# Query projection of an expert layer: place of two 1 MB transfers in the weight stream, order of the squares, place of the first weight split

**Profile.** One profiled execution on the slowest core, in us unless ns is written; L12 is line 12 of the kernel. 1 busy time (PEld: TensorE's weight loads), 2 busy tenths in 40 slices (PEclk: granted clock), 3 DMA queues, 4 the chain that ended last, 5 costly groups with the idle time before them and its releaser, 6 DMA issues.

```text
span 2289.1 us, 42965 instructions
## 1 busy us (share of the span) xinstructions
PE 2204.7 (96%) x15644; PEld 2039.0 (89%) x15644; DVE 1612.2 (70%) x2891; ACT 1193.7 (52%) x1739; POOL 317.8 (14%) x220
## 2 busy tenths in 40 slices
PE   7988999999998999999999999999999999999999
PEld 6886899999997788888899998789999999768999
DVE  6796469999859755555687654667667666866764
ACT  5455257777777655555544443634444434764443
POOL 5685100000007300000011000010000001231000
PEclk9999999999999999999999999889999999999999
DMA  5432545656553266656655653135565555304665
GB/s 164 142 103 83 172 152 186 184 186 185 184 179 109 85 190 185 190 187 190 201 185 173 178 167 119 54 102 174 173 182 178 173 174 185 111 19 133 186 180 180
DMA packets 107976, 359.57 MB, mean 157 GB/s; under 512 B 12992, under 2 KB 21568, under 8 KB 107760
## 3 DMA queue, kind: packets, MB, share of 16 engines
q1 hardware_dynamic: 105792, 354.04, 50.1%
q10 hardware_dynamic: 2096, 4.36, 0.5%
HBM read 356.22 MB, written 6.46 MB: 158 GB/s over the span
## 4 chain that ended last, share of the span: by engine, by line
PE 86%; DVE 7%; ACT 2%; POOL 2%; issue 1%; DMA 1%; SPq 0%; ACTq 0%; DVEq 0%; POOLq 0%
PE ps L547 20%; PE ps L549 19%; PE ps L548 19%; PE ps L853 15%; PE ps L785 3%; DVE big L1651 2%; DVE hot_keys L1642 1%; PE ps L1183 1%; DVE ring_lo L438 1%; POOL ring_lo L438 1%; POOL slot_t L2541 1%; ACT w_hi L432 1%; PE ps L1122 0%; POOL big L2560 0%; PE ps L918 0%
## 5 line engine op out<-in xcount | busy, mean ns | idle before, releaser
L432 ACT ACTIVATE w_hi<-ring 128x1024 fp32r<-128x1024 f32 x640 | 675.8, 1057 | 463.1 <-DMA ring<-in_ffn_in_dram 145.8
L438 DVE TENSOR_TENSOR ring_lo<-ring,w_hi 128x1024 fp32r<-128x1024 f32 x600 | 750.7, 1252 | 234.8 <-ACT w_hi L432 230.4
L547 PE MATMUL ps<-hw_hi,w_hi 128*128 128x272 f32 (+1 forms) x3104 | 895.5, 288 | 20.7 <-DVE h L1308 4.6
L549 PE MATMUL ps<-hw_hi,ring_lo 128*128 128x272 f32 (+1 forms) x3104 | 889.7, 287 | 0.0
L548 PE MATMUL ps<-hw_lo,w_hi 128*128 128x272 f32 (+1 forms) x3104 | 888.0, 286 | 0.0
L547 PEld LDWEIGHTS ps<-hw_hi,w_hi 128*128 128x128 f32 x3104 | 590.2, 190 | 33.8 <-issue 10.5
L549 PEld LDWEIGHTS ps<-hw_hi,ring_lo 128*128 128x128 f32 x3104 | 590.3, 190 | 0.0
L548 PEld LDWEIGHTS ps<-hw_lo,w_hi 128*128 128x128 f32 x3104 | 588.7, 190 | 0.3
L853 PE MATMUL ps<-w_hi,hid_parts 128*128 128x512 f32 x1024 | 280.8, 396 | 2.3 <-DVE hid_parts L1670 2.3
L853 PEld LDWEIGHTS ps<-w_hi,hid_parts 128*128 128x128 f32 x1024 | 193.6, 189 | 47.7 <-issue 2.5
L547 PE MATMUL ps<-gated_hi,w_hi 128*128 128x272 f32 (+1 forms) x704 | 201.7, 287 | 3.7 <-DVE big L1737 3.7
(11 more groups left out here) (440 smaller groups left out, 2576.7 us busy)
## 6 DMA issues: line engine op xcount, KB each, us to landing
ring<-in_ffn_in_dram SPq DMA_DIRECT2D x176, 512.0 KB, 3.6
ring<-in_down_dram SPq DMA_DIRECT2D x128, 512.0 KB, 3.6
ring<-in_up_dram SPq DMA_DIRECT2D x128, 512.0 KB, 3.6
ring<-in_ffn_out_dram SPq DMA_DIRECT2D x96, 512.0 KB, 3.8
ring<-in_a_in_dram SPq DMA_DIRECT2D x24, 512.0 KB, 3.6
ring<-in_xbc_dram SPq DMA_DIRECT2D x16, 512.0 KB, 3.6
ring<-in_conf_dram SPq DMA_DIRECT2D x16, 512.0 KB, 3.6
ring<-in_mix_out_dram SPq DMA_DIRECT2D x16, 512.0 KB, 3.6
```

What stands on the lines that cost most here:

```text
L432: nc.scalar.activation(w_hi[:, u % RING, :], ring[:, u % RING, :], ACT.Copy).then_inc(hi_done, 1)
L438: eng.tensor_tensor(ring_lo[:, u % RING, :], ring[:, u % RING, :], w_hi[:, u % RING, :].bitcast(F32), ALU.subtract).then_inc(split_done, 1)
L547: nc.tensor.matmul(bank_out, w_hi[:, b, w], hi(k0 + k), start=start and k == 0, stop=False)
L549: last = nc.tensor.matmul(bank_out, ring_lo[:, b, w], hi(k0 + k), start=False, stop=stop and k == m - 1)
```

**Timings so far.**

- median of 3 runs: 2286.92 us (2282.11, 2286.92, 2305.58)
- the profiled execution: time, span: 2290.97 us, 2289.1 us
- TensorE, VectorE, ScalarE, GpSimd busy: 96%, 70%, 52%, 14%
- TensorE on the chain that ended last: 86%
- 240 to 270 us: TensorE busy, granted clock: 28.11 us, 1.00
- 270 to 280 us: TensorE busy, granted clock, DMA share: 10.00 us, 0.83, 0.82
- 280 to 290 us: TensorE busy, granted clock, DMA share: 7.63 us, 1.00, 0.59
- 290 to 300 us: TensorE busy, granted clock, DMA share: 10.00 us, 1.00, 0.64
- GpSimd's sum of the squares (7 additions): from 266.26 us, 7.55 us long

**Task.**

```python
h = h + jnp.concatenate([y_ssd, y_conf], axis=-1) @ w_out[l]
h = h + peer_ffn(rmsnorm(h, norm_ffn_w[l]), peer_w_query[l], peer_sub_keys_1[l],
                 peer_sub_keys_2[l], peer_w_down[l], peer_w_up[l])
...
def peer_ffn(x, w_query, sub_keys_1, sub_keys_2, w_down, w_up):
    q = (xt @ w_query).reshape(t, PEER_HEADS, PEER_DKEY)      # 1024 -> 2048
    q1, q2 = jnp.split(q, 2, axis=-1)
    s1 = jnp.einsum("thd,hkd->thk", q1, sub_keys_1).astype(jnp.float32)
    s2 = jnp.einsum("thd,hkd->thk", q2, sub_keys_2).astype(jnp.float32)
    v1, i1 = lax.top_k(s1, PEER_TOPK)
    v2, i2 = lax.top_k(s2, PEER_TOPK)
...
```

**Patch.** In SyncE's program the keys are sent after two rounds of four query units (not one), and the store of `h` after three. In VectorE's program the `low` of the first query unit stands behind the `gain` of the seventh tile, not between addition and `gain` of the eighth. ScalarE squares each tile as soon as its addition is done, with the `high` of the first two query units behind the sixth and the seventh square; before, both came ahead of all eight squares.

```diff
@@ sync engine
-            stream("query", 0, 1)
+            stream("query", 0, 2)
             sp.wait_ge(hw_ready, 8 * NORM["peer"] + 8)
             sp.dma_start(keys_t.rearrange("p k c -> p (k c)"), a["keys"]).then_inc(keys_loaded, 16)
+            stream("query", 2, 3)
             sp.wait_ge(acc_free, OUT0["mix_out"] + KD)
             sp.dma_start(h_spill, h[:, :, META:T]).then_inc(h_spilled, 16)
-            stream("query", 1)
+            stream("query", 3)
             stream("down")
@@ vector engine, add_halves
                     V_.tensor_tensor(h[:, j, c0:T], ps[:, (0, 1, 2, 5)[j % 4], (j // 4) * SEQ:(j // 4 + 1) * SEQ],
                                      h[:, j, c0:T], ALU.add).then_inc(acc_free, 1)
-                    if j == KD - 1:
-                        low("query", 0)
                     dve.wait_ge(acc_free, OUT0[name] + j + 1)
                     gain(base, j, c0)
+                    if j == KD - 2:
+                        low("query", 0)
@@ scalar engine
-            high("query", 0)
-            high("query", 1)
-            squares("peer", META, acc_free, OUT0["mix_out"])
+            for k in range(KD):
+                act.wait_ge(acc_free, OUT0["mix_out"] + k + 1)
+                A_(sq[:, k, META:T], h[:, k, META:T], ACT.Square).then_inc(sq_ready, 1)
+                if 5 <= k < 7:
+                    high("query", k - 5)
```

**Effect.** The edit hardly moved the run time (-0.19%).

Over 20 runs each the kernel took 2293.42 us before and 2287.82 us after; the ratio of the kernels is put at 0.9981, with a 95% interval of 0.9972 to 0.9990. That is 4.4 us less (0.0019 of 2293.42), between 2.3 and 6.4 us; the two medians themselves differ by 5.6 us, inside that interval.

A forecast was written before the change was run, and what follows sets the result against it. The prediction took TensorE to bound this stretch, without idle time after its two gaps, so savings should reach the end. Its terms, 1.4 + 2.0 + 0.6 = 4.0 us, gave 2283 us, range 2277 to 2291.

The forecast's parts named there:

- The base: Whole kernel's time before the change: median of three runs, 2286.92 us, from which the saving was subtracted to give 2283 us.
- The first gap: After the output projection, before the first query matmul: with the first weight split sooner, only the addition is awaited; 1.4 us saved.
- The clock: First query unit, at lowered clock (0.83), some 1.7 us longer than 2.86; a smaller gap may avoid that; 0.6 us counted.
- The stop at the fifth query unit: TensorE gap of 2.5 us at the fifth query unit, its load behind keys and spill; about 2.0 us saved.
- slack of 2.5 us: At the query units: delay a load can take before TensorE waits, 5.0 - 2.5 = 2.5 us.
- the load behind the store: Query unit load issued behind the spill of `h`: may leave a TensorE gap of 0.5 us.
- The sum of the parts: Whole kernel: 1.4 + 2.0 + 0.6 = 4.0 us saved, or 0.17%.
- The strongest way to the other side: Later rounds: keys and spill each stop TensorE 2.5 us, against 3.9 saved; 1 us slower, 2288 us.

**Why the saving was foreseen in size, but neither its base nor the clock's part.**

The main cause of the measured 4.4 us: TensorE, which bounds this kernel (96% busy), runs the stretch from the output projection's last matmul to the first score matmul in 47.3 us; in two traces of the kernel before it took 52.0 and 50.7 us. The saving in the stretch, 3.5 to 4.8 us, agrees with the 4.4 us of the whole time, so what was saved there reached the end, as the prediction had it. The head of the stretch, up to the matmul of the mean of the squares, fell from 6.3 to 3.45 us; the tail behind it, from 45.7 and 44.4 to 43.8 us. The head was held by two things, the late first split with a lowered clock behind it on TensorE's side and GpSimd's sum of the squares; the tail was held by the load of the fifth query unit, which stood behind the keys and the store of `h` in the queue. In single traces of the changed kernel with one part altered, the stretch was 51.4 us with the squares put back, 53.3 us with keys and store sent together one round later, and 47.8 us with the first split put back; of the kernel before it was 51.1 us with only the transfers spread and 51.7 us with only the order on VectorE and ScalarE changed. So the gain needs early squares and separated transfers at the same time; the split's place adds 0.5 us (47.8 against 47.3).

- **The base: the step that failed.** The forecast was 4.0 us of saving taken from a median of three runs, 2286.92 us, hence 2283.0 us. Over twenty runs the same kernel has a median of 2293.42 us (2292.15 and 2292.69 us in two later sets of 19 and 13 runs), and the changed one 2287.82 us, 4.8 us above the forecast though inside its range of 2277 to 2291. The three runs lay between 2282.11 and 2305.58 us, a spread nearly six times the forecast saving; measured from the twenty-run median, 2283.0 us would have been 10.4 us of gain, against the measured 4.4 us (5.6 us between the medians). The absolute time was forecast no better than three scattered runs allow.

- **The first gap, ahead of the first query matmul, forecast to give 1.4 us: right as a reading, wrong as a price of its own.** It did shrink from 1.87 to 0.5 us. But in the changed kernel with the squares put back, late again, and the split sooner, the head was 6.6 us (6.3 before): TensorE reached the mean and idled 2.97 us for GpSimd's sum. With the squares early, the split's place was worth 1.15 us (head 4.60 without it, 3.45 with it). The prediction named the squares as what keeps the sooner start from being lost, and that was right; but it priced them at nothing, while the head had two paths of nearly the same length. Before, GpSimd's sum ended 5.8 us after the last output projection matmul and the first query unit 6.3 us after it. Shortening the unit's side alone could give about 0.5 us, as long as the sum ends at 5.8 us (an estimate from this trace; the sum ended at 6.5 and 7.3 us in the two traces with late squares and spread transfers); both sides together gave 2.9 us. Early squares without the sooner split gave 1.7 us (6.3 to 4.6), in an execution whose first unit ran at full clock.

- **The clock, forecast at 0.6 us: the term of the sum that was mis-sized.** The prediction read the first query unit as 1.7 us longer than the usual 2.86 and counted a third of that; the rows give 1.6 us. The unit took 4.44 us before, in both traces, with a granted clock of 0.83 in the 10 us stretch, and 2.95 us at 1.00 after: the whole 1.5 us came back. Without early squares that is no gain either. With only the transfers spread, the unit ran at full clock and the wait for the sum took 2.57 us instead; the head was 7.3 us.

- **The stop at the fifth query unit, whose load took 8.6 us behind keys and store, forecast to give 2.0 us: right in this pair of traces (1.9 us in the tail).** With only the transfers spread the tail was 43.7 us too, but a longer head took that back. The stop is worth about what the load takes beyond 6 us: loads of 7.30, 8.62, 9.66 and 9.88 us stopped TensorE for 1.0, 2.4, 3.4 and 4.0 us, and the one of 6.21 us behind the store alone for 0.2 us. The prediction's slack of 2.5 us over a usual 3.6 us says the same, and it gave 0.5 us to the load behind the store. What it didn't see is that the kernel before varies here, 2.4 us in one trace and 1.0 in another. In the Trainium skill, page "DMA: Bandwidth & Descriptors", section "Queues, rings and completion order", descriptors are consumed in ring order on each of the DMA engines; the 9.66 and 9.88 us of loads issued behind 2 MB, against a median of 3.7 us in the same traces, agree.

- **The sum of the parts: it holds for the whole change only.** The prediction put a price on each part and added them. Measured against the mean stretch of before (51.4 us), the transfers alone gave 0.3 us, the engines alone lost 0.3 us, and both gave 4.1 us; each is one trace, and the two traces of before differ by 1.3 us. The whole times agree: the ratios of the halves, 1.0002 (0.9985 to 1.0019) and 1.0015 (0.9999 to 1.0030), would add up to 1.0017, between 0.9994 and 1.0040 (an estimate from these intervals), and the full change measured 0.9981 (0.9972 to 0.9990). Two couplings do that. Changing the engines alone moves the issue of the fifth unit's load from 6.65 to 3.75 us after the projection's end, while the 2 MB are still ahead of it: its stop grows from 2.4 to 3.4 us and a lowered clock behind it costs another 1.5 us. Changing the transfers alone leaves the head to GpSimd's sum. The forecast of 4.0 us came near because it was made for all parts together. That it lies so near 4.4 us is partly luck: in the first pair of traces its three terms measured 1.4, 1.5 and 1.9 us, 4.8 us in all, and the stretch of before varies by more than the difference.

- **The strongest way to the other side,** a stop of 2.5 us behind the keys and another behind the store, for 1 us more in all, did not come: TensorE never stopped behind the keys, and 0.2 us behind the store. With both transfers ahead of one later load a stop did come, of 4.0 us.

What stays open: why the head was 7.3 us, and not 6.3, with only the transfers changed. GpSimd's sum began 0.5 us later and took 8.57 instead of 7.55 us there; in both kernels that had the first two weight halves (`high`) ahead of the squares and SyncE's loop of two rounds, the second unit's `high` was 0.4 to 0.5 us later than before. That this comes from the longer loop was not tried. In the whole time the order of the engines alone is told apart from the full change (its interval begins at 0.9999, the other ends at 0.9990), the transfers alone and the full change with the split put back (0.9988, 0.9974 to 1.0002) are not quite; the split into parts rests on single traces.

**What to carry to other kernels.**

Where an engine meets two inputs that come from different paths, price the end of each path, not the wait that is seen: a gap may be closed by one change and reopened by the other path 0.5 us later. Large side transfers in the queue of a weight stream go one at a time with a whole round of loads between them; what a load may take before it stops the matmuls (here 6 us, a ring of four units less the splits) can be read off one trace. And a forecast in absolute time needs a base of many runs: for a change of 0.2%, three runs spread over 1% are no base.

**What the runs showed of the hardware.**

VectorE and GpSimd slow each other on work in SBUF. While GpSimd summed squares in a row, the two halves of the eighth tile's `gain` took 0.82 and 0.97 us, as the timeline of VectorE in the second trace of the kernel before has them:

```profile
272.63 0.82 DVE L1266 TENSOR_SCALAR hw_hi<-h,vec 128x256 fp32r<-128x256 f32 x1
273.49 0.97 DVE L1267 SCALAR_TENSOR_TENSOR hw_lo<-h,vec,hw_hi 128x256 fp32r<-128x256 f32 x1
```

In the kernel after, with the squares spread, the same two took:

```profile
270.87 0.35 DVE L1267 TENSOR_SCALAR hw_hi<-h,vec 128x256 fp32r<-128x256 f32 x1
271.25 0.48 DVE L1268 SCALAR_TENSOR_TENSOR hw_lo<-h,vec,hw_hi 128x256 fp32r<-128x256 f32 x1
```

The changed kernel with the first split put back shows both in one execution: the first half of `gain`, begun during an addition, takes 0.82 us, and the second, begun after the addition's end at 270.73, takes 0.48 us.

```profile
269.54 1.19 POOL L2576 TENSOR_TENSOR sq<-sq 128x256 f32<-128x256 f32 x1 [2.48 <-ACT sq L2185]
270.06 0.82 DVE L1267 TENSOR_SCALAR hw_hi<-h,vec 128x256 fp32r<-128x256 f32 x1
270.92 0.48 DVE L1268 SCALAR_TENSOR_TENSOR hw_lo<-h,vec,hw_hi 128x256 fp32r<-128x256 f32 x1
```

GpSimd's seven additions took 8.57 us in a row with only the transfers changed, single ones from 0.74 to 1.73 us, and 0.97 us each when they were spread. The Trainium skill, page "GPSIMD Engine Reference", section "Key points", names contention with VectorE instructions that have two SBUF inputs or run in a 2-port mode; the second half of `gain`, which reads two tiles, agrees with 0.97 against 0.48 us. The first half, which reads one tile, was slowed as well (0.82 against 0.35 us); in which mode it ran no row shows.

The granted clock of TensorE fell behind stops of 3.0, 3.4 and 4.0 us (to 0.86 in the 10 us stretch with the stop or, for the last, 0.78 in the next one), and not behind stops of 2.6, 2.4 and 1.0 us. But in the kernel before it fell in the first query unit after a gap of only 1.9 us, in both traces, and not after gaps of 1.7 us at the same place in two other kernels. So the length of the gap alone doesn't settle it. Nor do the transfers: with a gap of 0.5 us a DMA share of 0.76 left the clock at 1.00, and it fell behind the stop of 3.0 us at a share of 0.45. What else makes the difference was not tried.

The same pair of 1 MB transfers ahead of a 512 KB load delays it by an amount that moves from run to run: the load took 8.62 and 7.30 us in two executions of the same program.
